# Second feed-forward layer of a decoder step: one plain pass, and seven products of combined halves for two thirds of the tokens

## The chip, the core and the metric

One inference step of a small hybrid decoder runs as one program on one core of one Trainium2 chip. The metric is the device time of one execution in microseconds. PE is the matmul engine (PEld its weight loads), DVE the vector engine, ACT the scalar engine, POOL the GpSimd engine, and SP the queue that issues most DMAs.

## What is computed

The model has 1024 channels, 1024 prompt tokens and 32 decode tokens, 1056 in all. It has two layers: a convolution module with a feed-forward layer, and stick-breaking attention with a second feed-forward layer, which the change is about:

```python
def swiglu(h, w_gate, w_up, w_down):
    return (jax.nn.silu(h @ w_gate) * (h @ w_up)) @ w_down

xp = xp + swiglu(rms_norm(xp, norm_ffn[l]), ffn_w_gate[l], ffn_w_up[l], ffn_w_down[l])
y_prompt = rms_norm(xp, final_norm)
```

The hidden width is 2816. `rms_norm` divides by the root of the mean square over the channels and multiplies by a gain per channel. Everything is float32.

## The kernel before

**Layout.** Activations lie transposed, channels on the 128 partitions and tokens along the free axis. The 1056 tokens make three token groups (`tg`) of 352, the 1024 channels eight chunks of 128 (`KC`), the 2816 hidden channels 22 chunks, and two of them a hidden group, 11 groups (`NG`).

**Split operands.** A product of float32 values is made of three matmuls on reduced-precision parts: each operand is split into a high part (`xh`, `wh`, `hh`) and a low part (`xl`, `wl`, `hl`), and high x high, high x low and low x high are added up in PSUM. So `project` (L1358) takes 8 chunks x 3 = 24 matmuls of 128x128 by 128x352 for one weight unit and one token group.

**Weights.** A unit is 128 x 1024 values (512 KB): for gate or up the 8 input chunks of one hidden chunk, for down half of the output chunks of one hidden group. A group has six units: gate, up, gate, up, and two of down. SP loads the units in the order of use into two buffers `w_raw` (`load_units`, L440; a load waits until the split two units back is done). POOL splits each (`split_units`, L605): a cast to `wh` (L613), then the subtraction to `wl` (L615), into a ring of four slots. A split waits for the load (`w_in`) and for PE (`w_done`: the unit four places back has been used).

**Order of the feed-forward layer.** The order of each engine is written out by hand. PE (`ffn`, L1485) runs gate and up of a group for both hidden chunks and the three token groups, and then the down product of the group before (`down_tile`, L1501: six matmuls into one of two PSUM buffers `DN`, 24 tiles a group). DVE (`ffn`, L1129) multiplies gate and up by the reciprocal root (`scale_by_root`, L977), gate's silu by up, makes `hl`, and adds each down tile to `x` (L1151); a down tile waits for the add two tiles back. ACT makes the silu (L796) and `hh` (L798).

**Before and behind it.** The attention output runs as 24 jobs (`OUT_JOBS`, L131: token groups 0 and 1 for each chunk, then group 2). DVE adds each job's result to `x` (L1330), and ACT and DVE sum the squares (L705, L969). After jobs 16 and 18 ACT and DVE split `x` of token groups 0 and 1 (`split_hi`, L715; `split_lo`, L971 to L973), after the last job that of group 2. Behind the layer POOL sums the squares for the final norm (`sum_squares`, L618, L625), PE reduces them (`mean_square`, L1378), DVE scales the result (`final_scale`, L1123 to L1126), and SP stores it.

Of the kernel before, what the change touches and what calls it, by code (L numbers as in the profile page):

```python
# [159 lines left out]
def build(nc, x_t, params, wstream, w_bands, conv_state, cache_kt, cache_v, page_table, bias_row, bias_dec,  # L160
# [119 lines left out]
    def tgs(tg):  # L280
        return slice(tg * TG, (tg + 1) * TG)
# [23 lines left out]
    class Norm:  # L305
        def __init__(self, name):
# [128 lines left out]
    def _(sp):  # L435
# [117 lines left out]
        for j, (u, tg) in enumerate(OUT_JOBS):  # L553
            if tg != 1 and unit < min(U_O + u + 5 + (8 if tg == 2 else 0), U_FFN1 + 2):
# [20 lines left out]
    def _(pool):  # L575
# [107 lines left out]
        dec_mask(Dec.a_mask, da_sb[0:NS, 2, :])  # L683
        for u in range(U_O + 7, U_FFN1 + 2):
            split_unit(u)

        split_units(U_FFN1 + 2, UNITS)
        sum_squares(n_fin)


    @block.scalar
    def _(act):
# [251 lines left out]
        for c in range(KC):  # L944
            split_hi(n_ffn1, "g_ffn1", c, 2)
        inv_rms(n_ffn1, 2, DN[1])
        ffn(f1, n_fin, None)


        inv_rms(n_fin, NTG - 1, B[NTG - 1])  # L950


    @block.vector
    def _(v):
# [361 lines left out]
        def dec_out():  # L1316
            v.wait_ge(Dec.o_hi, 2)
            for e in range(2):
# [4 lines left out]
                                ALU.subtract).then_inc(Dec.o_lo, 1)  # L1323

        v.wait_ge(Att.a, NATT)
        clear_ssq(n_ffn1)
        for j, (u, tg) in enumerate(OUT_JOBS):
            xt = x[:, u, tgs(tg)]
            v.wait_ge(l_o.done, l_o.base + j + 1)
            v.tensor_tensor(xt, banks[3 + j % 3][:, 0:TG], xt, ALU.add).then_inc(l_o.out, 1)  # L1330
            add_square(n_ffn1, tg, j)
            if j == max(DEC_SCORES):
                dec_max()
            elif j == max(DEC_VALUES):
                dec_out()
            elif j in (16, 18):
                for c in range(KC):
                    split_lo(n_ffn1, "g_ffn1", c, (j - 16) // 2)
        for c in range(KC):
            split_lo(n_ffn1, "g_ffn1", c, 2)  # L1340
        ffn(f1, n_ffn1, n_fin, None)
        for tg in range(1, NTG):
# [5 lines left out]
    def _(pe):  # L1348
# [460 lines left out]
```

## Time and profile before

| what | value |
|---|---|
| median of three runs | 2761.7 us (2754.06 to 2761.76) |
| the profiled execution | 2762.01 us, its span 2760.3 us |
| mean granted clock of PE over the span | 0.974 of full speed |
| busy share of the span | PE 97%, DVE 45%, POOL 34%, ACT 21% |
| chain that ended last, by engine | PE 93%, DVE 3%, the rest 1% each or less |
| its largest lines | L1368 (`project`) 60%, L1508 (`down_tile`) 17% |

A row of a timeline gives start and duration in microseconds, engine, line, operation, what is written and read, and in brackets how long the engine had been idle and what ended that. The second feed-forward layer runs from about 1987 us to about 2746 us.

### The profile page before, as it was taken

Reading aid. Unit: us, or ns where it says so; the run is one execution under the profiler, and the core shown is the slowest. Engines: PE = TensorE matmul, PEld = TensorE weight load, DVE = VectorE, ACT = ScalarE, POOL = GpSimd, SP = SyncE. Lnnn points to the kernel's source line nnn. Section 1 sums busy time; section 2 is a strip of 40 time slices with the busy share of each in tenths; the row PEclk is TensorE's granted clock in tenths of the full one; section 3 lists DMA queues with packets and bytes.
Section 4 is the critical chain, followed back from the end, with each engine's and each line's share of the span. In section 5 each row is a group of like instructions: output and inputs, shape, how many; then the busy total and the mean of one; then the engine's idle time right before and its main releaser. Section 6 shows DMA issues by size and latency. Waiting matters only on the chain.

```text
span 2760.3 us, 42885 instructions
## 1 busy us (share of the span) xinstructions
PE 2679.5 (97%) x17140; PEld 2637.1 (96%) x17140; DVE 1245.4 (45%) x2019; ACT 580.3 (21%) x1067; POOL 948.6 (34%) x687
## 2 busy tenths in 40 slices
PE   6999799999999999999999999999999999999998
PEld 6999598999999999999998999999899999999997
DVE  7566554333333333362255888611523333333336
ACT  4000433000000000041023888501210000000002
POOL 3232032322222222263223666504422222222224
PEclk9999899999999999999999999977899999999999
DMA  4334310111111111124325444333211111111111
GB/s 160 101 97 110 128 46 25 61 46 46 47 46 47 46 46 47 46 97 173 92 102 175 108 107 108 98 122 130 69 46 46 47 46 47 46 46 47 46 47 63
DMA packets 118990, 210.76 MB, mean 76 GB/s; under 512 B 33667, under 2 KB 77059, under 8 KB 118564
## 3 DMA queue, kind: packets, MB, share of 16 engines
q1 hardware_dynamic: 92356, 175.97, 21.4%
q10 hardware_dynamic: 26464, 32.29, 3.4%
q8 instruction: 135, 2.21, 0.3%
q14 instruction: 35, 0.29, 0.0%
HBM read 168.84 MB, written 39.39 MB: 75 GB/s over the span
## 4 chain that ended last, share of the span: by engine, by line
PE 93%; DVE 3%; ACT 1%; issue 1%; POOL 1%; DMA 1%; ACTq 0%; DVEq 0%; POOLq 0%; SPq 0%
PE bank L1368 60%; PE bank L1508 17%; PE bank L1614 5%; PE bank L1424 2%; PE bank L1598 2%; PE bank L1682 1%; PE bank L1585 1%; DVE xl L973 1%; PE bank L1586 1%; PE bank L1644 1%; POOL ssq L625 1%; DVE x L1126 0%; PE bank L1452 0%; PE bank L1588 0%; DMA u_ph<-u_phases 0%
## 5 line engine op out<-in xcount | busy, mean ns | idle before, releaser
L1368 PE MATMUL bank<-xh,wh 128*128 128x352 f32 x3456 | 1136.1, 329 | 44.0 <-DVE xl L973 18.1
L1368 PE MATMUL bank<-xh,wl 128*128 128x352 f32 x3456 | 1122.5, 325 | 0.0
L1368 PE MATMUL bank<-xl,wh 128*128 128x352 f32 x3456 | 1122.0, 325 | 0.0
L1368 PEld LDWEIGHTS bank<-xh,wh 128*128 128x128 f32 x3456 | 660.5, 191 | 52.5 <-issue 35.1
L613 POOL CAST wh<-w_raw 128x1024 fp32r<-128x1024 f32 x180 | 190.0, 1056 | 1506.9 <-PE bank L1368 1335.2
L1368 PEld LDWEIGHTS bank<-xl,wh 128*128 128x128 f32 x3456 | 661.6, 191 | 1.1 <-issue 0.2
L1368 PEld LDWEIGHTS bank<-xh,wl 128*128 128x128 f32 x3456 | 660.1, 191 | 0.0
L979 DVE TENSOR_TENSOR bank<-bank,rstd 128x352 f32<-128x352 f32 x312 | 150.3, 528 | 713.4 <-PE bank L1368 713.4
L615 POOL TENSOR_TENSOR wl<-w_raw,wh 128x1024 fp32r<-128x1024 f32 x180 | 450.6, 2503 | 14.4
L1508 PE MATMUL bank<-hh,wh 128*128 128x352 f32 x1056 | 343.1, 325 | 2.4 <-DVE x L1184 2.2
L1508 PE MATMUL bank<-hl,wh 128*128 128x352 f32 x1056 | 340.2, 322 | 0.0
L1508 PE MATMUL bank<-hh,wl 128*128 128x352 f32 x1056 | 339.8, 322 | 0.0
L1151 DVE TENSOR_TENSOR x<-bank,x 128x352 f32<-128x352 f32 x480 | 251.8, 524 | 181.2 <-PE bank L1508 181.2
L796 ACT ACTIVATE sg<-bank 128x352 f32<-128x352 f32 x132 | 61.5, 466 | 1175.2 <-DVE bank L979 1175.2
L1508 PEld LDWEIGHTS bank<-hh,wh 128*128 128x128 f32 x1056 | 198.8, 188 | 4.9 <-DVE x L1184 4.0
L1508 PEld LDWEIGHTS bank<-hl,wh 128*128 128x128 f32 x1056 | 199.0, 188 | 0.4
L1508 PEld LDWEIGHTS bank<-hh,wl 128*128 128x128 f32 x1056 | 198.9, 188 | 0.0
L1614 PE MATMUL bank<-at_sb,v_sb 128*128 128x128 f32 x1152 | 156.6, 279 | 0.4 <-DVE at_sb L1284 0.4
L1614 PEld LDWEIGHTS bank<-at_sb,v_sb 128*128 128x128 f32 x1152 | 142.0, 191 | 5.5 <-DVE at_sb L1284 0.6
L705 ACT ACTIVATE sq<-x 128x352 f32<-128x352 f32 x96 | 47.4, 495 | 244.1 <-DVE x L1330 159.0
L1201 DVE SCALAR_TENSOR_TENSOR stage<-bank,rstd 128x352 f32<-128x352 f32 x72 | 37.7, 523 | 133.0 <-PE bank L1368 128.5
L1145 DVE TENSOR_TENSOR hl<-bank,hh 128x352 fp32r<-128x352 f32 x132 | 69.3, 525 | 59.7 <-ACT hh L798 59.5
(160 smaller groups left out, 2403.6 us busy)
## 6 DMA issues: line engine op xcount, KB each, us to landing
w_raw<-wstream SPq DMA_DIRECT2D x196, 512.0 KB, 3.5
k_sb<-k_split SPq DMA_DIRECT2D x32, 256.0 KB, 4.0
kp<-cache_kt SPq DMA_DIRECT2D x16, 512.0 KB, 3.4
vp<-cache_v SPq DMA_DIRECT2D x16, 512.0 KB, 4.6
cv<-x_t ACTq DMA_DIRECT2D x3, 1408.0 KB, 13.5
x<-x_t SPq DMA_DIRECT2D x3, 1408.0 KB, 10.8
k_t<-stage ACTq DMA_DIRECT2D x8, 528.0 KB, 2.7
y_t<-x SPq DMA_DIRECT2D x24, 176.0 KB, 1.8
```

What stands on the lines that cost most here:

```text
L613: pool.tensor_copy(wh[:, slot], w_raw[:, r]).then_inc(w_hi, 1)
L615: pool.tensor_tensor(wl[:, slot], w_raw[:, r], wh[:, slot].bitcast(F32), ALU.subtract)\
L705: act.activation(sq[:, j % 2], tile, ACT.Square).then_inc(n.sq, 1)
L796: act.activation(sg[:, jj % 2], A[jj % 3][:, 0:TG], ACT.Silu).then_inc(f.silu, 1)
L979: return v.tensor_tensor(bank[:, 0:TG], bank[:, 0:TG], rstd[:, tgs(tg)], ALU.mult)
L1145: v.tensor_tensor(hl[:, slot, tgs(tg)], B[jj % 3][:, 0:TG], hh[:, slot, tgs(tg)].bitcast(F32), ALU.subtract).then_inc(f.lo, 1)
L1151: v.tensor_tensor(x[:, c, tgs(tg)], DN[n % 2][:, 0:TG], x[:, c, tgs(tg)], ALU.add).then_inc(f.add, 1)
L1368: mm = pe.matmul(out, a[:, slot, w], b[:, k, tgs(tg)], start=(k == 0 and i == 0), stop=(k == KC - 1 and i == 2))
L1424: mm = pe.matmul(DN[half][:, g * MP:(g + 1) * MP], bands[:, half, g * SHIFTS + n].rearrange("p q j -> p (q j)"), u_ph[:, c % 2, half * HAL ...
L1508: mm = pe.matmul(DN[n % 2][:, 0:TG], a[:, s + c // 4, w], b[:, 2 * parity + kk, tgs(tg)], start=first, stop=(kk == 1 and i == 2))
L1598: mm = pe.transpose(TB[g % 2][:, cols], s_sb[g % NZ][:, cols], ident[:])
L1614: mm = pe.matmul(out, v_sb[:, seg.low + b, DH * e:DH * e + P], at_sb[:, g % AT_TILES, seg.off + b * P:seg.off + (b + 1) * P], start=(g % P ...
```

## The change

Token group 0 goes through the layer first, in a pass of its own ("narrow"): per hidden group four units of gate and up and two of down, with 352 tokens. Then the weights are read again for token groups 1 and 2 together ("wide"). There gate and up of a hidden group are each a 2x2 block product: two hidden chunks (128 each) by two halves of the input channels (512 each) by two token groups. Instead of eight block products seven are made (Strassen's scheme in Winograd's form), of weights and of `x` combined by sums and differences, each 4 chunks x 3 = 12 matmuls:

- The combinations of `x` (`mix_x`, with `scale_x`, `mixed_hi`, `mixed_lo`, `wide_hi`, `wide_lo`) are made by ACT and DVE during the narrow pass, their high and low parts kept in `xc`, which takes the place of `xh` and `xl`.
- The combinations of weights (`combine_step`, four instructions of 128x512 per pair of units) are made by DVE in the raw buffers, of which there are now four, and in `s_two`, `s_three`, `s_four`. POOL splits a pair into four slots, in halves (`split_pair`): the first slot from raw halves, the second to fourth after all four combinations.
- DVE joins the seven products (`step` in `wide_group`), PE waits for some of these steps, and the down adds of the group before stand between them.
- Only token group 0 is split at job 16 of the attention output. DVE sums the squares of the final norm, those of token group 0 in wide groups 1 to 4.

The diff, cut to its core:

```diff
+PRODS, ACT_STEPS, DVE_STEPS = 14, 10, 26
...
+SPLIT_ORDER = [("x", c) for c in range(KC)] + \
+              [(b, k) for k in range(HALF_K) for b in ("T4", "T2", "T1", "T3")] + \
+              [(b, k) for b in ("B11", "B21", "B22") for k in range(HALF_K)]
+B_AT = {"B11": (0, 1), "B21": (HALF_K, 1), "B22": (HALF_K, 2)}
+PRODUCTS = (("B11", 0, 0), ("T4", 0, 1), ("T2", 1, 0), ("T1", 1, 1), ("T3", 2, 0), ("B21", 2, 1), ("B22", 3, 0))
+GATE_BANKS, UP_BANKS = (0, 1, 2, 3), (4, 5, 0, 1)
...
+RAW_WIDE = 6 * NG - 2
...
+        def load_raw(r, index, slots):
+            sp.wait_ge(w_split, RAW + U_FFN1 + slots)
+            sp.dma_start(raws[r % 4], wstream[U_FFN1 + index]).then_inc(w_in[r % 4], 16)
+        load_raw(0, 0, -1)
+        load_raw(1, 1, 0)
+        sp.wait_ge(Dec.o_lo, 2)
+        load_raw(2, 2, 0)
+        load_raw(3, 3, 0)
+        for g in range(NG):
+            r, first = raw_narrow(g), stream_of(g)
+            for i in range(6 if g else 4):
+                if r + i >= 4:
+                    load_raw(r + i, first + i, r + i - 3)
+        for g in range(NG):
+            r, slots, first = raw_wide(g), slots_wide(g), stream_of(g)
+            for i, (index, until) in enumerate(((0, -2), (2, -2), (1, 0), (3, 0))):
+                load_raw(r + i, first + index, slots + until)
+            for i in range(2):
+                load_raw(r + 4 + i, (first + 4 if g else stream_of(NG)) + i, slots + 4)
+        for i in range(2):
+            load_raw(raw_wide(NG) + i, stream_of(NG) + i, slots_wide(NG) - 2)
...
+        def split_part(slot, cols, source, last):
+            part = wh[:, slot % RING, cols]
+            pool.tensor_copy(part, source).then_inc(w_hi, 1)
+            splits[0] += 1
+            pool.wait_ge(w_hi, splits[0])
+            ins = pool.tensor_tensor(wl[:, slot % RING, cols], source, part.bitcast(F32), ALU.subtract)
+            if last:
+                ins.then_inc(w_split, 1)
+        def split_pair(r, slot, pair):
+            a, b = raws[r % 4], raws[(r + 1) % 4]
+            low, high = slice(0, KC // 2 * P), slice(KC // 2 * P, KC * P)
+            raw_landed(r)
+            raw_landed(r + 1)
+            pool.wait_ge(w_done, slot + 2)
+            split_part(slot, low, a[:, low], False)
+            split_part(slot, high, b[:, high], True)
+            pool.wait_ge(Wide.combined, 4 * (pair + 1))
+            pool.wait_ge(w_done, slot + 3)
+            split_part(slot + 1, low, s_two[:], False)
+            split_part(slot + 1, high, b[:, low], True)
+            pool.wait_ge(w_done, slot + 4)
+            split_part(slot + 2, low, s_three[:], False)
+            split_part(slot + 2, high, a[:, high], True)
+            pool.wait_ge(w_done, slot + 5)
+            split_part(slot + 3, low, s_four, True)
...
-            elif j in (16, 18):
+            if j in (16, 18):
                 inv_rms(n_ffn1, (j - 16) // 2, Z[(j - 16) // 2])
+            if j == 16:
                 for c in range(KC):
-                    split_hi(n_ffn1, "g_ffn1", c, (j - 16) // 2)
-        for c in range(KC):
-            split_hi(n_ffn1, "g_ffn1", c, 2)
+                    split_hi(n_ffn1, "g_ffn1", c, 0)
         inv_rms(n_ffn1, 2, DN[1])
...
+            wide_step(g, 0, 0, s1, banks[GATE_BANKS[0]][:, 0:TG], ACT.Copy)
+            wide_step(g, 1, 5, sg22, banks[UP_BANKS[1]][:, 0:TG], ACT.Silu)
+            wide_step(g, 2, 6, lnv[:], banks[GATE_BANKS[3]][:, 0:TG], ACT.Silu)
+            wide_step(g, 3, 7, sg11, banks[GATE_BANKS[0]][:, 0:TG], ACT.Silu)
+            wide_step(g, 4, 9, sg12, banks[GATE_BANKS[2]][:, 0:TG], ACT.Silu)
+            act.wait_ge(Wide.prod, PRODS * g + 8)
+            wide_step(g, 5, 2, s1, banks[UP_BANKS[0]][:, 0:TG], ACT.Copy)
...
+        def mixed_lo(k, first):
+            for n, block in ((5, "T4"), (4, "T2"), (2, "T1"), (3, "T3"))[first:first + 2]:
+                v.wait_ge(n_ffn1.hi, SPLIT_ORDER.index((block, k)) + 1)
+                v.tensor_tensor(xc[:, wide_tile(block, 1, k)], x_mix[n],
+                                xc[:, wide_tile(block, 0, k)].bitcast(F32), ALU.subtract).then_inc(n_ffn1.ready, 1)
...
+        def combine_step(pair, n):
+            g, up = pair // 2, pair % 2
+            r = raw_wide(g) + 2 * up
+            a, b = raws[r % 4], raws[(r + 1) % 4]
+            low, high = slice(0, KC // 2 * P), slice(KC // 2 * P, KC * P)
+            if n == 0:
+                for i in (r, r + 1):
+                    v.wait_ge(w_in[i % 4], 16 * (i // 4 + 1 + (U_FFN1 // 2 if i % 4 < 2 else 0)))
+                v.wait_ge(w_split, RAW + U_FFN1 + slots_wide(g) + (4 if up else -2))
+                v.tensor_tensor(s_three[:], a[:, low], b[:, low], ALU.subtract).then_inc(Wide.combined, 1)
+                return
+            v.wait_ge(Wide.combined, 4 * pair + n)
+            if n == 1:
+                v.tensor_tensor(b[:, low], b[:, low], b[:, high], ALU.add).then_inc(Wide.combined, 1)
+            elif n == 2:
+                v.tensor_tensor(s_two[:], b[:, low], a[:, low], ALU.subtract).then_inc(Wide.combined, 1)
+            else:
+                v.tensor_tensor(s_four, a[:, high], s_two[:], ALU.subtract).then_inc(Wide.combined, 1)
...
+            for n in range(4):
+                combine_step(2 * g + 1, n)
+            a, b, c, e = (banks[i][:, 0:TG] for i in GATE_BANKS)
+            gate22, up22 = banks[UP_BANKS[1]][:, 0:TG], c
+            step(s2, b, s1, ALU.add, prod=3, act=1)
+            step(s3, b, s1, ALU.add, prod=5)
+            step(gate22, c, s3, ALU.add, after=2)
+            step(e, e, s3, ALU.add)
+            step(gate22, gate22, root[1], ALU.mult, after=3)
+            step(e, e, root[0], ALU.mult, after=4)
+            step(a, a, root[0], ALU.mult, prod=6)
+            step(c, c, s2, ALU.add, prod=7)
+            step(c, c, root[1], ALU.mult, after=8)
...
+            step(c, c, s2, ALU.add, prod=14)
+            add_down(0)
+            step(c, c, root[1], ALU.mult, after=20)
+            add_down(1)
+            step(c, c, sg12, ALU.mult, after=21)
+            add_down(2)
+            hidden_lo(1, 1, up22, 7)
+            add_down(3)
+            hidden_lo(1, 0, e, 8)
+            add_down(4)
+            hidden_lo(0, 0, a, 9)
+            add_down(5)
+            hidden_lo(0, 1, c, 10)
+            for n in range(6, 16):
+                add_down(n)
+                if g + 1 < NG and n < 10:
+                    combine_step(2 * g + 2, n - 6)
...
+        for block, k in late:
+            wide_lo(block, k)
...
+        for g in range(NG):
+            wide_group(g)
+            if 1 <= g <= KC // 2:
+                for c in (2 * g - 2, 2 * g - 1):
+                    add_square(n_fin, 0, c)
...
+                wide_add_down(NG - 1, KC * t + c)
+                if t:
+                    final_scale(0, c)
...
-        pe.wait_ge(l_o.out, l_o.base + 6 + len(OUT_JOBS) - 1)
-        ffn(f1, U_FFN1, n_ffn1, n_fin, late_ffn1)
-        mean_square(n_fin, NTG - 1, B[NTG - 1], NTG * KC)
+        pe.wait_ge(l_o.out, l_o.base + 6 + len(OUT_JOBS))
...
+        def wide_pair(g, up, slot):
+            bank_of = dict(zip("abce", (banks[i][:, 0:TG] for i in (UP_BANKS if up else GATE_BANKS))))
+            steps, turned = DVE_STEPS * g, ACT_STEPS * g
+            for n, (block, part, half) in enumerate(PRODUCTS):
+                out = bank_of["aebcbac"[n]]
+                if half == 0:
+                    unit_ready(slot + part)
+                if n == 0:
+                    if not up:
+                        wait_count(pe, Wide.dve, steps)
+                elif n == 1 and up:
+                    pe.wait_ge(Wide.dve, steps + 2)
+                elif n == 2 and up:
+                    pe.wait_ge(Wide.act, turned + 2)
+                elif n == 3 and up:
+                    pe.wait_ge(Wide.act, turned + 4)
+                elif n == 4:
+                    pe.wait_ge(Wide.dve, steps + (10 if up else 1))
+                elif n == 5:
+                    pe.wait_ge(Wide.act, turned + (6 if up else 1))
+                elif n == 6:
+                    pe.wait_ge(Wide.dve, steps + (12 if up else 3))
+                for k in range(HALF_K):
+                    if g == 0 and not up:
+                        pe.wait_ge(n_ffn1.ready, SPLIT_ORDER.index((block, k)) + 1)
+                    w = slice((HALF_K * half + k) * P, (HALF_K * half + k + 1) * P)
+                    hi, lo = xc[:, wide_tile(block, 0, k)], xc[:, wide_tile(block, 1, k)]
+                    for i, (weights, data) in enumerate(((wh, hi), (wh, lo), (wl, hi))):
+                        mm = pe.matmul(out, weights[:, (slot + part) % RING, w], data,
+                                       start=(n < 4 and k == 0 and i == 0), stop=(k == HALF_K - 1 and i == 2),
+                                       skip_group_check=True)
+                        if half == 0 and k == 0 and i == 0:
+                            mm.then_inc(w_done, 1)
+                mm.then_inc(Wide.prod, 1)
...
+        for g in range(NG):
+            slot = U_FFN1 + raw_narrow(g)
+            narrow_gate_up(g, slot)
+            if g:
+                narrow_down(g - 1, slot + 4)
+        pe.wait_ge(f1.lo, f1.hidden + 2 * NG + 3)
+        for g in range(NG):
+            slot = U_FFN1 + slots_wide(g)
+            wide_pair(g, False, slot)
+            wide_pair(g, True, slot + 4)
+            if g:
+                wide_down(g - 1, slot + 8)
+            else:
+                narrow_down(NG - 1, slot + 8)
+        wide_down(NG - 1, U_FFN1 + slots_wide(NG))
+        mean_square(n_fin, 2, banks[2], 3 * KC)
```

Here `raw_landed` waits for a load, `hidden_lo` makes `hl`, `add_down` adds a down tile to `x`, and `down_products` is the former `down_tile` for given columns. `narrow_gate_up` and `narrow_down` do for one token group what `gate_up` and `down` did for three. At narrow group 10 the first four `combine_step` stand behind the adds of chunks 2 to 5.

## Rows read from the trace of the kernel before

**Rows 1.** Busy time by stretch, second feed-forward layer; engine: busy us (instructions)
```profile
core 0: us, PE busy (x) PEld busy (x) DVE busy (x) ACT busy (x) POOL busy (x), PEclk, DMA share, GB/s
2050.00:2150.00 100.00, 100.00 (x630) 99.99 (x629) 33.32 (x67) 9.60 (x21) 32.14 (x20) 1.00 0.14 44
2150.00:2250.00 100.00, 100.00 (x630) 99.97 (x629) 38.93 (x76) 6.81 (x15) 29.82 (x17) 1.00 0.17 53
```
**Rows 2.** PE's waits from 2060 us to the end: total, times, longest
```profile
PE bank L1380 <- POOL ssq L625: 5.1, 2, 4.9
```
**Rows 3.** DVE's timeline, end of a gate and up, and two adds of down tiles
```profile
2287.02 0.52 DVE L1151 TENSOR_TENSOR x<-bank,x 128x352 f32<-128x352 f32 x1
2287.46 0.52 DVE L1141 TENSOR_TENSOR bank<-bank,sg 128x352 f32<-128x352 f32 x1
2287.98 0.53 DVE L1151 TENSOR_TENSOR x<-bank,x 128x352 f32<-128x352 f32 x1
...
2299.46 0.53 DVE L1151 TENSOR_TENSOR x<-bank,x 128x352 f32<-128x352 f32 x1 [0.43 <-PE bank L1508]
2300.42 0.52 DVE L1151 TENSOR_TENSOR x<-bank,x 128x352 f32<-128x352 f32 x1 [0.43 <-PE bank L1508]
```
**Rows 4.** POOL's timeline, first group of the layer
```profile
2026.49 1.04 POOL L613 CAST wh<-w_raw 128x1024 fp32r<-128x1024 f32 x1 [0.32 <-PE bank L1368]
2027.61 2.41 POOL L615 TENSOR_TENSOR wl<-w_raw,wh 128x1024 fp32r<-128x1024 f32 x1
2030.33 1.04 POOL L613 CAST wh<-w_raw 128x1024 fp32r<-128x1024 f32 x1 [0.31 <-PE bank L1368]
```
**Rows 5.** Timelines of PE and DVE in the attention output
```profile
1953.64 11.01 DVE L973 SCALAR_TENSOR_TENSOR xl<-x,par,xh 128x352 fp32r<-128x352 f32 x8 [0.98 <-ACT xh L716]
1965.23 0.63 PE L1368 MATMUL bank<-xh,wh 128*128 128x352 f32 x1 [2.73 <-DVE x L1330]
1969.85 6.96 DVE L973 SCALAR_TENSOR_TENSOR xl<-x,par,xh 128x352 fp32r<-128x352 f32 x8
1977.40 0.40 PE L1368 MATMUL bank<-xh,wh 128*128 128x352 f32 x1 [2.75 <-DVE x L1330]
```
**Rows 6.** PE by 1 us stretches: busy us (matmuls), granted clock, DMA share, GB/s
```profile
1964.00:1965.00 1.00, 0.00 (x0) 1.00 0.80 205
1965.00:1966.00 1.00, 0.77 (x3) 0.50 0.71 287
1967.00:1968.00 1.00, 1.00 (x5) 0.50 0.00 0
1968.00:1969.00 1.00, 1.00 (x6) 0.79 0.00 0
1969.00:1970.00 1.00, 1.00 (x9) 1.00 0.00 0
...
1978.00:1979.00 1.00, 1.00 (x7) 0.83 0.09 33
1981.00:1982.00 1.00, 1.00 (x5) 0.50 0.00 0
1982.00:1983.00 1.00, 1.00 (x7) 0.96 0.00 0
```
**Rows 7.** DMA issues from 1990 us on: size each, median us to landing
```profile
w_raw<-wstream SPq DMA_DIRECT2D x61, 512.0 KB, 3.5
```
**Rows 8.** Low parts on DVE beside splits on POOL: timelines; durations min/median/max in ns
```profile
1955.11 1.11 POOL L600 CAST wh<-w_raw 128x1024 fp32r<-128x1024 f32 x1 [0.17 <-PE bank L1368]
1955.24 1.35 DVE L973 SCALAR_TENSOR_TENSOR xl<-x,par,xh 128x352 fp32r<-128x352 f32 x1
1956.30 2.56 POOL L602 TENSOR_TENSOR wl<-w_raw,wh 128x1024 fp32r<-128x1024 f32 x1
1956.52 2.71 DVE L973 SCALAR_TENSOR_TENSOR xl<-x,par,xh 128x352 fp32r<-128x352 f32 x1
...
L973 DVE SCALAR_TENSOR_TENSOR xl<-x,par,xh x96: 570/581/2729, 425.0 to 1994.4; 128x352 fp32r<-128x352 f32 x96
```
**Rows 9.** DVE and ACT by line and shape: busy us, mean ns; L969: min/median/max ns
```profile
L1031 DVE TENSOR_TENSOR c_odd<-bank,w_band 128x512 f32<-128x512 f32 x8 | 5.5, 692 | 11.1 <-PE bank L1424 11.1
L979 DVE TENSOR_TENSOR bank<-bank,rstd 128x352 f32<-128x352 f32 x312 | 150.3, 528 | 713.4 <-PE bank L1368 713.4
L969 DVE TENSOR_TENSOR ssq<-ssq,sq x48: 508/526/2765, 369.2 to 1988.4; 128x352 f32<-128x352 f32 x48
L796 ACT ACTIVATE sg<-bank 128x352 f32<-128x352 f32 x132 | 61.5, 466 | 1175.2 <-DVE bank L979 1175.2
```
**Rows 10.** POOL by line and shape: busy us, mean ns
```profile
L655 POOL TENSOR_TENSOR s_first<-ssq,s_first 128x512 f32<-128x512 f32 x16 | 20.5, 1280 | 33.9 <-DVE ssq L1276 33.9
L629 POOL MEMSET q_dec<- 128x512 f32 x1 | 0.5, 529 | 0.0
```
**Rows 11.** The tail: timelines of DVE and POOL; DVE by line: mean ns
```profile
2738.55 0.53 DVE L1184 TENSOR_TENSOR x<-bank,x 128x352 f32<-128x352 f32 x1 [0.43 <-PE bank L1508]
2738.01 13.15 POOL L625 TENSOR_TENSOR ssq<-ssq,sq 128x352 f32<-128x352 f32 x11
L1126 DVE SCALAR_TENSOR_TENSOR x<-x,par,rstd 128x352 f32<-128x352 f32 x24 | 16.0, 721 | 0.0
```

More of the change, by code:

```diff
@@ L305, in build, with __init__ @@
     class Norm:
[L306 removed]
+        def __init__(self, name, split=True):
             self.sq = sem(name + "_sq")
@@ L553, in _ @@
         for j, (u, tg) in enumerate(OUT_JOBS):
-            if tg != 1 and unit < min(U_O + u + 5 + (8 if tg == 2 else 0), U_FFN1 + 2):
+            if tg != 1 and unit < min(U_O + u + 5 + (8 if tg == 2 else 0), U_FFN1):
                 load_unit(unit)
@@ new lines, in _, with wide_step, hidden_tile @@
+        for g in range(NG):
+            narrow(g)
+        for block in ("B21", "B22"):
+            for k in range(HALF_K):
+                wide_hi(block, k)
+        s1 = xg[:, 0]
+        sg11, sg12, sg22 = ssq[:, tgs(1)], ssq[:, tgs(2)], sg_more[:]
+        def wide_step(g, n, dve, out, source, function):
+            act.wait_ge(Wide.dve, DVE_STEPS * g + dve)
+            act.activation(out, source, function).then_inc(Wide.act, 1)
+        def hidden_tile(g, unit, t):
+            return hh1[:, 2 * ((NG + g) % 2) + unit, t * TG:(t + 1) * TG]
@@ L953, in _ @@
+        table(LN_EXP_SET)
+        inv_rms(n_fin, 0, banks[0])
+        for t in range(2):
+            for c in range(KC):
+                act.wait_ge(f1.add, f1.outs + 2 + KC * NG + 16 * (NG - 1) + KC * t + c + 1)
+                square(n_fin, KC * (t + 1) + c, x[:, c, tgs(t + 1)])
+                if t and c == KC // 2:
+                    inv_rms(n_fin, 1, banks[1])
+        inv_rms(n_fin, 2, banks[2])
     @block.vector
@@ L1335, in _, with narrow_add @@
                 dec_out()
-            elif j in (16, 18):
+            if j == 16:
                 for c in range(KC):
[L1338 to L1341, printed above, removed]
+                    split_lo(n_ffn1, "g_ffn1", c, 0)
+        def narrow_add(g, c):
+            n = KC * g + c
+            v.wait_ge(f1.down, f1.outs + n + 2)
+            v.tensor_tensor(x[:, c, tgs(0)], DN[n % 2][:, 0:TG], x[:, c, tgs(0)], ALU.add).then_inc(f1.add, 1)
@@ new lines, in narrow_lo @@
+        def narrow_lo(g, cc):
+            n, tile = 2 * g + cc, 2 * (g % 2) + cc
+            v.wait_ge(f1.hi, f1.hidden + n + 3)
+            v.tensor_tensor(hl1[:, tile, 0:TG], B[cc][:, 0:TG], hh1[:, tile, 0:TG].bitcast(F32), ALU.subtract)\
+             .then_inc(f1.lo, 1)
+        late = [(b, k) for b in ("B21", "B22") for k in range(HALF_K)]
+        for g in range(NG):
+            narrow_scale(g, 0)
+            narrow_gate(g, 0)
+            narrow_lo(g, 0)
+            if g in range(2, 10, 2):
+                mixed_lo(g // 2 - 1, 0)
+            narrow_scale(g, 1)
+            if g:
+                narrow_add(g - 1, 0)
+            narrow_gate(g, 1)
+            if g:
+                narrow_add(g - 1, 1)
+            narrow_lo(g, 1)
+            for c in range(2, KC if g else 2):
+                narrow_add(g - 1, c)
+                if g == NG - 1 and c < 6:
+                    combine_step(0, c - 2)
+            if g in range(1, 9, 2):
+                mix_x(g // 2)
+            elif g in range(2, 10, 2):
+                mixed_lo(g // 2 - 1, 2)
+            elif g == 9:
+                for k in range(HALF_K):
+                    wide_lo("B11", k)
@@ new lines, in down_products @@
+        def down_products(slot, tile, columns, c, n, release):
+            pe.wait_ge(f1.add, f1.outs + n + 1)
+            first = True
+            for kk in range(2):
+                w = slice(((c % 4) * 2 + kk) * P, ((c % 4) * 2 + kk + 1) * P)
+                for i, (a, b) in enumerate(((wh, hh1), (wh, hl1), (wl, hh1))):
+                    mm = pe.matmul(DN[n % 2][:, 0:TG], a[:, (slot + c // 4) % RING, w], b[:, tile + kk, columns],
+                                   start=first, stop=(kk == 1 and i == 2))
+                    if first and release:
+                        mm.then_inc(w_done, 1)
+                    first = False
+            mm.then_inc(f1.down, 1)
@@ new lines, in narrow_gate_up @@
+        def narrow_gate_up(g, slot):
+            for cc in range(2):
+                for i in range(2):
+                    unit_ready(slot + 2 * cc + i)
+                pe.wait_ge(f1.lo, f1.hidden + 2 * g + cc + 2)
+                project((slot + 2 * cc) % RING, 0, A[cc], None, True, (n_ffn1.ready, 0) if g + cc == 0 else None)
+                project((slot + 2 * cc + 1) % RING, 0, B[cc], f1.up, True)
+                if g + cc == 0:
+                    mean_square(n_ffn1, 2, DN[1], len(OUT_JOBS))
@@ new lines, in narrow_down, with wide_down @@
+        def narrow_down(g, slot):
+            pe.wait_ge(f1.lo, f1.hidden + 2 * g + 5)
+            if g == 0:
+                pe.wait_ge(n_ffn1.ln, 3)
+            for c in range(KC):
+                if c % 4 == 0:
+                    unit_ready(slot + c // 4)
+                down_products(slot, 2 * (g % 2), slice(0, TG), c, KC * g + c, c % 4 == 0)
+        def wide_down(g, slot):
+            pe.wait_ge(Wide.dve, DVE_STEPS * (g + 1))
+            for n in range(16):
+                c, t = (n // 2, n % 2) if g < NG - 1 else (n % KC, n // KC)
+                if n % KC == 0 if g < NG - 1 else n == 0 or n == 4:
+                    unit_ready(slot + c // 4)
+                release = n % KC == 0 if g < NG - 1 else n in (0, KC + 4)
+                down_products(slot, 2 * ((NG + g) % 2), slice(t * TG, (t + 1) * TG), c, KC * NG + 16 * g + n, release)
+                if g == NG - 1 and n == 2:
+                    mean_square(n_fin, 0, banks[0], KC)
+                elif g == NG - 1 and n == KC + 3:
+                    mean_square(n_fin, 1, banks[1], 2 * KC)
```

195 lines of the change are left out of this document (182 added, 13 removed).

## The prediction

> **What bounds the layer now.** I read the busy time by stretch first, then PE's waits, then the timelines of DVE and POOL. In the second feed-forward layer PE is busy 100% at 2.4 GHz, 630 matmuls in each 100 us, with DVE at 33 to 39% and POOL near 30% [rows 1]: a matmul costs 0.159 us. From 2060 us to the end PE waits 5.1 us in all, in the tail [rows 2]. So the layer lasts as long as its matmuls, and a removed one is worth 0.159 us as long as no other engine enters the chain. DVE starts an instruction every 0.44 to 0.53 us (0.49 taken; 0.53 where it needs the one before), and a down tile of six matmuls comes every 0.955 us [rows 3]. POOL splits a unit of weights in 1.04 + 0.08 + 2.40 + 0.11 = 3.63 us; asked for one every 24 matmuls (3.84 us), it still waits for PE [rows 4].
>
> **Removed.** Gate and up of two token groups took 192 matmuls per hidden group and take 168: 24 x 11 x 0.159 = **-42.0 us**. The matmuls of the narrow pass and of the down product stay as many as they were.
>
> **Start.** In the attention output PE idles 2.73 and 2.75 us while DVE makes eight low parts each for token groups 0 and 1 [rows 5], and after each idle the granted clock is 0.50 (1.2 GHz) for about 3.4 us [rows 6], which costs another 1.7. The splits of group 1 leave this place: -4.45. PE now waits for the last output's add (0.53 plus the signal): +0.6. Net **-3.85 us**. The low parts of group 2 lay beside matmuls and were free.
>
> **Narrow pass.** PE takes a unit per 3.81 us, POOL makes one per 3.63. The weights are read a second time; a load lands in 3.5 us [rows 7], and SP issues it when the split four units back is done, some 11 us ahead: hidden. SP issues them in the order of use, with nothing else behind them before the outputs. The mixing of x adds 36 DVE instructions with two SBUF operands (0.58 us alone). Such an instruction waits until POOL's running one ends (1.35 us in all behind a cast, 2.71 behind a subtraction), and POOL's next one grows by 0.07 to 0.16 [rows 8]: 36 x 0.15 = 5.4 us of the 66 x 0.18 = 12 that POOL has spare. DVE itself has half of each 22.9 us group free. **0 us**, covered by POOL's spare time; rival 3 is what it costs without.
>
> **Wide pass.** Here the added waits form a ring. For each pair of units DVE makes four combinations (128x512 each), and POOL waits for all four before it splits the pair's second slot. The buffers of the sums are single, so DVE's combinations for the up pair wait until POOL has split all four slots of the gate pair. They stand at the head of DVE's group, and queued behind them is the first step, `s2 = b + s1`, for which PE waits before its fifth product, T3.
> Prices first. A DVE instruction of 512 columns takes 0.69, and whether the second source is in PSUM or in SBUF makes no difference at 352 (0.528 and 0.526) [rows 9]. Of a half unit on POOL the subtraction of 512 columns has a row, 1.28. No row has the cast: it lies between 0.52, half of 1.04, and 0.68; a memset of that size takes 0.53 [rows 10]. I take 0.61, nearer to a fixed start plus half the columns as the subtractions show it, so 0.61 + 0.08 + 1.28 + 0.11 = 2.08 a half, between 1.82 (half of 3.63) and 2.2.
> The ring, from E, the end of the gate pair's fourth combination: POOL's slots two and three and the half slot four are five halves, 10.35 us with the signal. Then the up pair's four combinations, while POOL goes on to the up pair's first slot, which waits for nothing. Alone they would take 2.8. Beside POOL each but the first waits for one POOL instruction [rows 8]: 0.69, the rest of a cast held back about 0.5, 0.56, a subtraction, 0.56, a cast, 0.56 make 4.75, which I take as it is nearest to those rows. Then `s2`, 0.6. PE may start T3 at E + 15.7.
> PE's own way from E: the gate pair's combinations stand between adds 6 to 9 of the down product before. Two PSUM buffers let PE run two tiles ahead, so its last tile ends at E + 0.49 + 4 x 0.955 = E + 4.4; then four products of 12 matmuls, 7.6: E + 12.0. So **PE stalls 3.7 us in each group**, between 0.5 (halves at 1.82, combinations at 2.8) and 4.8 (halves at 2.2, combinations at 5.3). Both idles of 2.7 us brought 3.4 us at 1.2 GHz [rows 6], so +1.7 with each stall, between 0 and 3.4.
> Weighed against a rule: in the row a DVE instruction with two SBUF operands lengthens POOL's by 0.16 us at most. The Trainium skill (SBUF — State Buffer, "SBUF: two separate sides") says that whichever of the two starts first holds the shared ports for its whole instruction and the other is blocked fully. By that rule the four combinations would take 5.3 us instead of 4.75, and the time would be some 6 us more.
> DVE paces the down product, too. Behind the last product it has 0.75 us of backlog and 14 instructions up to add 6, then add and combination by turns, 1.15 to 1.2 us against 0.955 per tile. E comes 11.7 us after the last product and the last tile ends at 16.1 instead of 15.26: +0.85 in nine groups.
> Sums. Groups 2 to 10: 9 x (3.7 + 1.7 + 0.85) = **+56.3**. Group 0: the combinations stand in a narrow down product (+0.4), E is 0.3 before PE's start, and eight late low parts on DVE hold POOL 1.2 longer, so T3 may start at E + 17.0: a stall of 9.1, clock 1.7, **+11.2**. Group 1: only eight narrow tiles lie in between, so E is 3.0 after PE's start: 3.0 + 15.7 - 7.6 = 11.1, clock 1.7, **+12.8**. Squares of the final norm in groups 1 to 4, two DVE instructions with two SBUF operands each: **+1**. ACT's ten instructions of 0.47 [rows 9] per group lie beside PE.
>
> **Tail.** The sums of squares move from POOL to DVE: an add, a scaling and a sum for each of the last eight tiles, 1.5 us against 0.955. In return POOL's chain (13.15 us for eleven sums) and the scalings at 0.72 beside it are gone [rows 11]. From the last 16 tiles to the end I count 8 x 1.0 + 8 x 1.5 + 0.5 + 16 x 0.5 + 2.3 = 30.8; now it is 2760.3 - 2738.55 + 9 x 0.955 = 30.3 [rows 11]. **0 us**, between -3 and +5.
>
> **Sum**: -42.0 - 3.85 + 56.3 + 11.2 + 12.8 + 1 = +35.5. The profiled execution took 2762.0 us, 0.3 over the median, so 2797. All good ends together give about 2745, all bad ones 2830.
>
> **Rivals.**
> 1. The stall is there, but POOL is seldom in the way or the clock holds. With combinations at 2.8 the stalls are 1.95, 7.35 and 9.35. With the clock lost in groups 0 and 1 alone: -45.85 + 0.4 + 9.05 + 11.05 + 9 x 2.8 + 1 = +1, **2763**; lost everywhere 2778; with contention but no loss in groups 2 to 10, 2782. For it: no row shows a stall under 2 us that lost the clock. Against: both of 2.7 us did [rows 6].
> 2. Faster: the ring closes in time. Place: PE before T3. Price: half units at 1.82 and free combinations make 9.1 + 2.8 + 0.6 = 12.5, a stall of 0.5; groups 0 and 1 then lose 7.9 and 9.6, nine groups 0.5 + 0.85: -45.85 + 17.5 + 12.2 + 1 = -15, **2747**. It decides once a group loses under 2 us in all. For: no row splits half a unit, so a price in proportion is possible. Against: POOL's 512 columns take 1.28, not 1.20 [rows 10], and nothing holds POOL back while DVE combines.
> 3. POOL falls behind in the narrow pass: if each mixing instruction stops POOL for its whole 0.58, 20.9 us meet 12 spare: 2797 + 9 = **2806**, more with a clock loss. Against: POOL's instructions grow by 0.16 at most [rows 8].
>
> **How the numbers follow.** The forecast, 2785 to 2812, has 0.52. Rival 1: 0.18, of which 0.10 within 0.3% (8.3 us, about what a measurement of this kernel can tell from no change) and 0.08 slower. Rival 2: 0.13. Rival 3: 0.10. What I don't see: 0.07, as 0.02 faster, 0.02 same, 0.03 slower. So slower 0.73, same 0.12, faster 0.15. The range 2757 to 2816 leaves out what is faster (0.15) and some 0.04 above.
>
> **What the profile will show.** If I am right: 264 fewer matmuls; the narrow pass without idles, 22.9 us a group; in the wide pass an idle of PE of 3 to 4 us per group that ends on DVE's `s2`; before it combinations of 0.7 to 2 us, as POOL lets them; a clock of 0.50 for some us behind each; a group every 48 us. A group in under 44 us, or no idle before T3, makes the ring wrong. Idles in the narrow pass that end on POOL make rival 3 right, a clock of 1.00 behind the stalls rival 1.

## The result and the profile after

The changed kernel took 2798.5 us (median of four runs, 2795.98 to 2801.78), the kernel before, measured beside it, 2757.88 us (four runs, 2751.68 to 2761.76): a ratio of 1.0142, with a 95% interval of 1.0123 to 1.0161. It is slower by 1.4%, with 264 matmuls less. The profiled execution is the longest of the four, 2801.78 us.

The page of the changed kernel, its span, PE's row and the granted clock in 40 slices:

```profile
span 2800.0 us, 42240 instructions
PE 2668.2 (95%) x16876; PEld 2616.4 (93%) x16876; DVE 1437.2 (51%) x2271; ACT 596.0 (21%) x1109; POOL 1305.9 (47%) x1014
PEclk9999899999999999999999999886999989999998
```

Before there were 17,140 matmuls, so the change does what it says. What it saves is lost in the slices from 2240 us on. PE's waits from 1950 us to the end (total, times, longest) say where; before, only the tail had any from 2060 us on [rows 2].

```profile
PE bank L2144 <- DVE xg L1665: 39.8, 10, 6.1
PE bank L2144 <- issue: 8.9, 1, 8.9
...
PE bank L2144 <- POOL wl L788: 2.8, 1, 2.8
PE bank L2157 <- DVE x L1653: 1.7, 1, 1.7
```

L2144 is the matmul of the seven products and L1665 the step that joins them, here always the first, `s2` (it lies in the buffer `xg`). Group 1 waits 6.11 us for it and groups 2 to 10 wait 33.7 in nine times, 3.74 each. The 8.9 us is the same wait in group 0: no releaser is shown for it, but T3, the fifth product, starts there 0.11 us after `s2` ends (2250.89 and 2251.00).

Busy time by stretch (columns as in [rows 1]), the narrow pass and eight wide groups:

```profile
2010.00:2242.00 232.00, 232.00 (x1449) 230.56 (x1447) 152.22 (x207) 34.83 (x77) 207.42 (x123) 1.00 0.41 128
2300.00:2700.00 400.00, 369.82 (x2207) 365.41 (x2206) 233.29 (x417) 41.32 (x93) 287.72 (x270) 0.96 0.19 66
```

In the narrow pass PE is busy 100%, though POOL is busy 89%. Its groups of 144 matmuls come every 22.94 us (the same tile at 2092.26 and, three groups on, at 2161.09), 0.159 each as in [rows 1]. In the wide pass PE is idle for 30.2 of 400 us.

How one wide group gets there is seen best from DVE's timeline (start, duration), from the fourth combination of a gate pair to `s2`:

```profile
2523.33 0.68 DVE L1577 TENSOR_TENSOR q_dec<-w_raw,s_two 128x512 f32<-128x512 f32 x1
...
2533.90 0.97 DVE L1569 TENSOR_TENSOR s_three<-raw_more 128x512 f32<-128x512 f32 x1 [4.74 <-POOL wl L788]
2534.90 1.67 DVE L1573 TENSOR_TENSOR raw_more<-raw_more 128x512 f32<-128x512 f32 x1
2536.60 0.98 DVE L1575 TENSOR_TENSOR s_two<-raw_more 128x512 f32<-128x512 f32 x1
2537.61 1.63 DVE L1577 TENSOR_TENSOR q_dec<-raw_more,s_two 128x512 f32<-128x512 f32 x1
2539.17 0.51 DVE L1665 TENSOR_TENSOR xg<-bank,xg 128x352 f32<-128x352 f32 x1
```

The same stretch on POOL:

```profile
2524.08 0.61 POOL L785 CAST wh<-s_two 128x512 fp32r<-128x512 f32 x1 [8.71 <-DVE q_dec L1577]
2524.77 1.30 POOL L788 TENSOR_TENSOR wl<-s_two,wh 128x512 fp32r<-128x512 f32 x1
...
2532.49 1.28 POOL L788 TENSOR_TENSOR wl<-q_dec,wh 128x512 fp32r<-128x512 f32 x1
2533.71 0.61 POOL L785 CAST wh<-raw_more 128x512 fp32r<-128x512 f32 x1
2534.40 1.62 POOL L788 TENSOR_TENSOR wl<-raw_more,wh 128x512 fp32r<-128x512 f32 x1
2535.96 1.07 POOL L785 CAST wh<-raw_more 128x512 fp32r<-128x512 f32 x1
2537.11 1.59 POOL L788 TENSOR_TENSOR wl<-raw_more,wh 128x512 fp32r<-128x512 f32 x1
```

And PE around the end of it:

```profile
2535.94 0.32 PE L2144 MATMUL bank<-xc,wl 128*128 128x352 f32 x1
2539.83 0.92 PE L2144 MATMUL bank<-xc,wh 128*128 128x352 f32 x2 [3.57 <-DVE xg L1665]
```

The ring of the prediction is there, link by link. The gate pair's fourth combination ends at E = 2524.01. POOL makes five halves until 2533.77. DVE, idle for 4.74 us, then makes the up pair's four combinations until 2539.24, and `s2` behind them. PE goes on with T3 at 2539.83, E + 15.8, while it had stopped at 2536.26, E + 12.3. The combinations and POOL's next two halves stretch each other: an instruction of 0.69 us takes 0.97 to 1.67, a cast of 0.61 takes 1.07, a subtraction of 1.28 takes 1.6.

PE by stretches of 1 us behind this stall (busy, matmuls, granted clock, DMA share, GB/s):

```profile
2538.00:2539.00 1.00, 0.00 (x0) 1.00 0.12 49
2540.00:2541.00 1.00, 1.00 (x4) 0.50 0.00 0
2542.00:2543.00 1.00, 1.00 (x5) 0.51 0.00 0
2543.00:2544.00 1.00, 1.00 (x8) 1.00 0.00 0
```

After the stall PE runs at 1.2 GHz for 3 to 3.4 us in groups 2 to 10, as in [rows 6]; in groups 0 and 1, with stalls of 8.94 and 6.11 us, for 5.3 us. With both losses `s2` comes every 47.98 us (group 1 at 2298.13, group 10 at 2729.94), where 264 matmuls at 0.159 us are 41.97.

### The profile page after: what moved, and what is told of

Read it like the earlier page. It is cut to its first block, busy times and chain, and to the rows that moved or that the text cites. A ratio compares the mean times of both kernels' runs of the same rounds, so it can differ in the third digit from the quotient of the medians.

```text
span 2800.0 us, 42240 instructions
## 1 busy us (share of the span) xinstructions
PE 2668.2 (95%) x16876; PEld 2616.4 (93%) x16876; DVE 1437.2 (51%) x2271; ACT 596.0 (21%) x1109; POOL 1305.9 (47%) x1014
## 4 chain that ended last, share of the span: by engine, by line
PE 81%; DVE 10%; POOL 5%; issue 2%; ACT 1%; DMA 1%; ACTq 0%; DVEq 0%; POOLq 0%; SPq 0%
PE bank L1764 46%; PE bank L1904 8%; PE bank L2144 7%; PE bank L2010 5%; PE bank L2157 3%; POOL wl L788 3%; PE bank L1820 3%; PE bank L1994 2%; DVE x L1653 1%; PE bank L2078 1%; DVE bank L1665 1%; PE bank L1981 1%; POOL wh L785 1%; PE bank L1982 1%; DVE xl L1181 1%
## 5 line engine op out<-in xcount | busy, mean ns | idle before, releaser
L1764 PE MATMUL bank<-xh,wh 128*128 128x352 f32 x2752 | 909.6, 331 | 41.3 <-DVE xl L1181 17.4
L1764 PE MATMUL bank<-xl,wh 128*128 128x352 f32 x2752 | 896.6, 326 | 0.0
L1764 PE MATMUL bank<-xh,wl 128*128 128x352 f32 x2752 | 896.0, 326 | 0.0
L1764 PEld LDWEIGHTS bank<-xh,wh 128*128 128x128 f32 x2752 | 528.5, 192 | 50.2 <-issue 33.7
L1764 PEld LDWEIGHTS bank<-xh,wl 128*128 128x128 f32 x2752 | 527.8, 192 | 0.0
L2144 PE MATMUL bank<-xc,wh 128*128 128x352 f32 x1232 | 312.0, 337 | 51.6 <-DVE xg L1665 39.8
L706 POOL TENSOR_TENSOR wl<-w_raw,wh 128x1024 fp32r<-128x1024 f32 x116 | 296.0, 2552 | 9.3
L2144 PEld LDWEIGHTS bank<-xc,wh 128*128 128x128 f32 x1232 | 227.0, 200 | 54.9 <-issue 51.6
L2144 PE MATMUL bank<-xc,wl 128*128 128x352 f32 x616 | 205.7, 334 | 0.0
L788 POOL TENSOR_TENSOR wl<-raw_more,wh 128x1024 fp32r<-128x1024 f32 (+1 forms) x88 | 168.0, 1909 | 7.0
L788 POOL TENSOR_TENSOR wl<-w_raw,wh 128x1024 fp32r<-128x1024 f32 (+1 forms) x88 | 167.6, 1905 | 7.0
```

The source lines that it names most:

```text
L706: pool.tensor_tensor(wl[:, slot], w_raw[:, r], wh[:, slot].bitcast(F32), ALU.subtract)\
L788: ins = pool.tensor_tensor(wl[:, slot % RING, cols], source, part.bitcast(F32), ALU.subtract)
L1764: mm = pe.matmul(out, a[:, slot, w], b[:, k, tgs(tg)], start=(k == 0 and i == 0), stop=(k == KC - 1 and i == 2))
L2144: mm = pe.matmul(out, weights[:, (slot + part) % RING, w], data, start=(n < 4 and k == 0 and i == 0), stop=(k == HALF_K - 1 and i == 2), s ...
```

## The experiments

**1. The first step put ahead of the combinations.** In `wide_group` three combinations go behind `s2` and the fourth behind the third step, so that `s2` no longer stands in line behind work that waits for POOL:

```diff
-            for n in range(4):
-                combine_step(2 * g + 1, n)
...
             step(s2, b, s1, ALU.add, prod=3, act=1)
+            for n in range(3):
+                combine_step(2 * g + 1, n)
             step(s3, b, s1, ALU.add, prod=5)
             step(gate22, c, s3, ALU.add, after=2)
+            combine_step(2 * g + 1, 3)
```

> The same instructions as the changed kernel, in another order on DVE: in each wide group the step s2, for which PE waits before T3, comes ahead of the up pair's combinations, three of which follow it and the fourth stands behind gate22. Theory A (the stall is s2 queued behind combinations that wait for POOL): the idles before T3 go in groups 2 to 10 (9 x 3.7, and 1.7 each for the clock, about 49 us); group 0's idle of 8.9 shrinks to about 2.7, since s2 then still stands behind eight late low parts, and of group 1's two idles only the first, 2.8, stays. About 2798 - 63 = 2735 us, some 0.99 of the kernel before. Theory B (PE waits at T3 for the weights, POOL being too slow for seven split slots): the idles stay and end on POOL instead, 2785 to 2800.

Measured: 2735.71 us (2731.91 to 2737.2) beside 2760.62 of the kernel before, ratio 0.9911 (0.9894 to 0.9927). PE's waits at the seven products, and eight groups by busy time:

```profile
PE bank L2145 <- POOL wl L788: 5.5, 2, 2.8
PE bank L2145 <- issue: 2.6, 1, 2.6
```

```profile
2300.00:2700.00 400.00, 399.97 (x2487) 396.00 (x2486) 260.71 (x484) 45.56 (x101) 313.40 (x293) 1.00 0.20 72
```

No wait is left in groups 2 to 10, the clock stays at 2.4 GHz and a group takes 42.5 us on average (`s2` of group 2 at 2320.66, of group 10 at 2660.47). Group 1 keeps two idles on POOL, 2.83 and 2.68 us, where one was expected. The combinations still run beside POOL and are still stretched (0.98, 1.66 us): contention alone costs nothing as soon as nothing waits behind it. In the changed kernel a group takes 47.85 us between the same two places (2347.14 and 2729.94). So 5.4 us of a group were the place of four instructions in DVE's queue: 3.7 of stall and, as the rest, about 1.7 of clock.

**2. POOL held back.** POOL waits for the up pair's four combinations before it splits the pair's first slot, which needs none of them:

```diff
             pool.wait_ge(w_done, slot + 2)
+            if pair % 2:
+                pool.wait_ge(Wide.combined, 4 * (pair + 1))
             split_part(slot, low, a[:, low], False)
```

> One wait more than in the changed kernel: POOL begins the up pair's first slot only when DVE has made the up pair's four combinations. So they run without POOL beside them. Theory A (POOL's instructions hold DVE's up): they take 2.8 us instead of 5.3, each stall before T3 falls from 3.7 to about 1.3; about 25 us less from that, and up to 17 more if a stall of 1.3 leaves the clock at 2.4 GHz: 2756 to 2774. If the combinations are long for another reason they stay at 5.3 and the time at 2798 or a little more.

Measured: 2754.96 us (2750.15 to 2760.71), ratio 0.998 (0.9969 to 0.999). DVE's timeline, with POOL silent from 2502.35 to 2505.52:

```profile
2502.48 0.70 DVE L1571 TENSOR_TENSOR s_three<-raw_more 128x512 f32<-128x512 f32 x1 [4.72 <-POOL wl L788]
...
2504.67 0.69 DVE L1579 TENSOR_TENSOR q_dec<-raw_more,s_two 128x512 f32<-128x512 f32 x1
2505.28 0.52 DVE L1667 TENSOR_TENSOR xg<-bank,xg 128x352 f32<-128x352 f32 x1
```

PE's waits and the same eight groups:

```profile
PE bank L2146 <- DVE xg L1667: 15.4, 10, 3.9
...
2300.00:2700.00 400.00, 388.53 (x2410) 383.35 (x2409) 238.02 (x467) 44.31 (x100) 299.83 (x291) 1.00 0.20 73
```

Alone the four take 2.9 us instead of 5.3, so 2.4 us of each stall was contention between DVE and POOL. Nine stalls of some 1.28 us are left ((15.4 - 3.9) / 9), and behind these the clock stays at 1.00. The profiled execution is the shortest of the ten, with a mean clock of 0.974 where the others have 0.970 to 0.973, so that the clock held behind every stall there too isn't shown. A wait *added* to POOL, which has time to spare, brings some 43 us.

**3. PE kept busy in the stall.** Before PE waits for `s2` it makes 20 matmuls whose results are not used (3.2 us, in a PSUM buffer that is free then):

```diff
                 elif n == 4:
+                    if not up:
+                        for i in range(20):
+                            pe.matmul(banks[4][:, 0:TG], ...)
                     pe.wait_ge(Wide.dve, steps + (10 if up else 1))
```

> The changed kernel with 20 matmuls more per gate pair (their result is not used), put before PE's wait for T3, where PE idles 3.7 us: 3.2 us of work in that gap. Theory A (each stall also costs 1.7 us of half clock): in groups 2 to 10 the clock stays at 2.4 GHz, T3 starts at the same point of the ring, so 9 x 1.7 = 15 us less, about 2783, with 220 matmuls more. If the clock cost nothing: 2798 as before. If the added work delays T3: more than 2798, up to 35 us more.

Measured: 2780.83 us (2777.36 to 2783.64), ratio 1.007 (1.0053 to 1.0087). PE's waits, and the eight groups:

```profile
PE bank L2148 <- DVE xg L1665: 12.1, 11, 4.8
...
2300.00:2700.00 400.00, 395.81 (x2454) 390.85 (x2453) 247.72 (x447) 42.69 (x97) 292.72 (x274) 1.00 0.20 69
```

With 220 matmuls *more* the kernel is 17.7 us shorter than the changed one. The ring is untouched, its four combinations take 5.4 us as before (2429.49 to 2434.88 in one group), but the granted clock stays at 1.00, and a group takes 46.3 us on average (`s2` of groups 2 and 10 at 2341.47 and 2712.10) instead of 47.85. The clock is a cost of its own, about 1.5 us a group by this run and 1.7 by the first.

**4. The attention output with its old work.** Eight DVE instructions like the removed low parts are put back behind job 18 of the attention output; what they write is written again later:

```diff
+            elif j == 18:
+                for c in range(KC):
+                    v.scalar_tensor_tensor(out=xl[:, c, tgs(1)], in0=x[:, c, tgs(1)], ...)
```

> The changed kernel with eight DVE instructions more behind job 18 of the attention output, of the form and size of the low parts of token group 1 that the change took from that place (their result is not used). The idle of 2.75 us in front of a later output job and the 3.4 us at half clock behind it come back: the layer starts about 4.4 us later after the first idle than in the changed kernel. If other work hides them there, no idle.

Measured, one run: 2797.83 us. PE's timeline at the start of the layer in the kernel before, then from the first idle on in the changed kernel and in this one:

```profile
1986.78 0.32 PE L1368 MATMUL bank<-xh,wh 128*128 128x352 f32 x1
```

```profile
1969.65 0.63 PE L1764 MATMUL bank<-xh,wh 128*128 128x352 f32 x1 [2.85 <-DVE x L1584]
1987.42 0.40 PE L1764 MATMUL bank<-xh,wh 128*128 128x352 f32 x1 [0.66 <-issue]
```

```profile
1962.70 0.63 PE L1768 MATMUL bank<-xh,wh 128*128 128x352 f32 x1 [2.71 <-DVE x L1584]
1974.85 0.40 PE L1768 MATMUL bank<-xh,wh 128*128 128x352 f32 x1 [1.47 <-DVE x L1584]
1984.23 0.40 PE L1768 MATMUL bank<-xh,wh 128*128 128x352 f32 x1 [1.51 <-issue]
```

The stretch from the end of the first idle to the start of the layer, 96 matmuls, is 17.8 us and becomes 21.5: +3.8 (before: 21.6, from 1965.23 to 1986.78). Not all of that is the added work's. PE runs at 1.2 GHz for 6.1 us behind the first idle here, for 3.3 in the changed kernel; in the second and third experiment, which lack the added work, it does so for 6.0 and 6.2 us, and the stretch takes 18.9 and 19.0. Compared with these the added work costs 2.5 to 2.6 us: an idle of 1.47 (2.75 was expected) and 0.85 more at the start of the layer. Behind the 1.47 the clock stays at 1.00, so the expected 3.4 us at half clock didn't come back.

**5. The first groups too.** On top of the first experiment, group 0's combinations come earlier in the narrow pass, and those for group 1 change places with the low parts of group 0's hidden values:

```diff
+            if g == NG - 1:
+                combine_step(0, 0)
+                combine_step(0, 1)
             narrow_scale(g, 1)
...
+                if g:
+                    hidden_lo(*hidden[n - 2])
+                else:
+                    combine_step(2, n - 2)
```

> The reordered kernel of the first call, with the gate pair's combinations made earlier at the two places where the wide pass starts: two of group 0's ahead of the last narrow scaling, and group 1's behind adds 2 to 5 (the low parts of the hidden tiles follow later). Theory A (what is left in groups 0 and 1 is the same ring, started too late): group 1's wait for POOL of 2.8 and the half clock behind it go, of group 0's 2.6 and 2.7 about 2 in all; 5 to 7 us less than the reordered kernel's 2735.7, about 2730. If POOL's speed alone sets these waits, they stay: 2735.

Measured: 2733.45 us (2730.81 to 2734.94), ratio 0.9897 (0.988 to 0.9915), not told apart from the first experiment's 0.9911 (0.9894 to 0.9927). Its waits at the seven products:

```profile
PE bank L2149 <- issue: 2.9, 1, 2.9
PE bank L2149 <- DVE hl L1673: 2.0, 1, 2.0
```

The waits for POOL are gone, but a wait for the low parts that now come later has taken their place, and group 0's wait stays. Of 8.1 us 4.9 are left: a small gain at most.

**6. The first experiment without the saving.** In its order, 12 matmuls whose results are not used are added to each pair, 264 in all, so that PE does as many as with eight products:

```diff
                 elif n == 4:
+                    for i in range(12):
+                        pe.matmul(banks[3 if up else 4][:, 0:TG], ...)
```

> The reordered kernel with 12 matmuls more in each pair (result not used), as many as the eighth block product would take: 264 in all. Where PE has no idle left before T3, each must cost its 0.159 us: 264 x 0.159 = 42 us, less some 4 where groups 0 and 1 still idle, so 2735.7 + 38 to 42 = 2774 to 2778, slower than the kernel before. In the changed kernel 220 matmuls more, in its idles, cost nothing. If some other engine sets the pace of the reordered kernel, the added matmuls cost clearly less than 38.

Measured: 2772.91 us (2766.95 to 2778.89), ratio 1.0037 (1.0025 to 1.0049); the eight groups:

```profile
2300.00:2700.00 400.00, 400.00 (x2496) 397.48 (x2494) 240.46 (x445) 41.21 (x93) 293.12 (x277) 1.00 0.19 69
```

Against the first experiment that is 0.0126 of 2760 us, +35 (the spans of the profiled executions differ by 44): where PE has no idle, a removed matmul brings about what [rows 1] say, 42 us for 264, as the added ones also fill some 3.5 us of the idles of groups 0 and 1 (8.1 us there, 4.6 here). Without that saving the rest of the change, two passes with combinations and joins, would be slower than before by 0.37%.

## Why the prediction was right

The forecast was +35.5 us and the profiled execution came out 39.8 longer (by the medians it is 40.6). 4.4 of that lies ahead of the change's place (the first idle of [rows 5] ended at 1965.23 before and at 1969.65 here; in the other runs of this code it ended between 1957.6 and 1968.0). From there to the end it is 830.35 us against 795.07, +35.3. By its steps:

- **Removed, -42.0**: 264 matmuls, as many as named; the sixth experiment gives 35 to 44 for as many.
- **Start, -3.85**: -3.8 by the two traces (21.55 us and 17.77 from the first idle to the layer). The fourth experiment bears out 2.5 of it, as idle; the 1.7 for the clock stands in the trace before [rows 6], but did not return with the work.
- **Narrow pass, 0**: held. A group takes 22.94 us (forecast 22.9). Rival 3 fell: beside the mixing POOL still waits for PE. DVE's mixing, then POOL beside it:

```profile
2037.94 1.16 DVE L1543 TENSOR_TENSOR xc<-sg_more,xc 128x352 fp32r<-128x352 f32 x1
2039.03 1.35 DVE L1543 TENSOR_TENSOR xc<-ssq,xc 128x352 fp32r<-128x352 f32 x1
```

```profile
2038.96 1.05 POOL L785 CAST wh<-w_raw 128x1024 fp32r<-128x1024 f32 x1 [0.24 <-PE bank L1764]
2040.09 2.55 POOL L788 TENSOR_TENSOR wl<-w_raw,wh 128x1024 fp32r<-128x1024 f32 x1
```

- **The ring, 3.7 + 1.7 a group**: 3.74 of stall, and 1.5 to 1.7 of clock. Two sizes in it were off and offset each other. A half on POOL takes 1.93 us (0.61 for the cast, as taken, and 1.28, but the next cast starts 0.05 before the recorded end), so the five halves took 9.8 instead of 10.35. The contended combinations took 5.3 instead of 4.75. So it is in part luck that E + 15.7 for T3 came out at E + 15.8.
- **The rule weighed there**: the runs side with the Trainium skill (SBUF — State Buffer, "SBUF: two separate sides"), by which the combinations take 5.3: it is 5.34 here. In the other price two things failed. It let the first combination go free, which already takes 0.97 us beside a cast; and it carried over the lengthening of POOL's instructions, 0.07 to 0.16, from [rows 8], while beside 512 columns it is 0.3 to 0.46. That is less than the other's whole 0.69, but each of POOL's instructions began here when DVE's was already under way (2534.40 beside 2533.90 to 2534.87), so these rows don't measure a whole block.
- **DVE as the pace of the down product, +0.85 a group**: mostly wrong. DVE's backlog behind the last product was overrated: E came 11.0 us after the last product (forecast 11.7), and its 16 tiles took 15.54 us (2512.89 to 2528.43) against 15.28, so +0.26.
- **Squares, +1**: they lengthen the stalls of the groups behind them, 3.96 to 4.01 us in groups 2 to 5 against 3.50 to 3.57 in groups 6 to 10, some 1.8 in all. This lies inside the 47.98 us.
- **Group 0, +11.2**: 8.94 of stall and 2.6 of clock, since PE runs at 1.2 GHz until 2256.26, longer than the 3.4 us of [rows 6]. **Group 1, +12.8**: about right, but in two idles, since T2 already waits for the pair's second slot on POOL:

```profile
2251.00 0.92 PE L2144 MATMUL bank<-xc,wh 128*128 128x352 f32 x2 [8.94 <-issue]
2287.07 0.96 PE L2144 MATMUL bank<-xc,wh 128*128 128x352 f32 x2 [2.84 <-POOL wl L788]
2298.79 0.92 PE L2144 MATMUL bank<-xc,wh 128*128 128x352 f32 x2 [6.11 <-DVE xg L1665]
```

T3 starts at 2298.79, 15.7 us after this group's E (2283.09), as forecast. PE began the pair at 2280.24 and would have come to T3 at 2287.84 (+7.6): 11.0 us late (forecast 11.1), and the clock behind it, again 2.6. The clock lost behind the first idle delays nothing more, since it lies ahead of the second wait.

- **Tail, 0**: +3.0, inside its bounds. From the last 16 tiles to the end it is 33.3 us (2766.69 to 2800.0), where 30.8 was counted and 30.3 stood before. An unpriced wait is in it: DVE's first sum of squares waits for ACT, an add stands behind it, and PE waits 1.7 us for that add.

```profile
2771.97 0.53 DVE L1177 TENSOR_TENSOR ssq<-ssq,sq 128x352 f32<-128x352 f32 x1 [2.66 <-ACT sq L841]
2772.41 0.52 DVE L1653 TENSOR_TENSOR x<-bank,x 128x352 f32<-128x352 f32 x1
```

Summed from these: -42.0 - 3.8 + 9 x (47.98 - 41.97) + 8.9 + 11.0 + 2.6 and 1.7 of clock behind groups 0 and 10 + 3.0 = +35.5, of +35.3. The clock behind group 1 lies inside the nine groups.

**Rivals 1 and 2** describe what the second and first experiments made. With POOL out of the way the stall shrank to 1.28 us and the clock held in the profiled execution, 2755 us by the median (2763 had been worked out for rival 1, with 1.95 us and two clock losses). Rival 2's closed ring needed no cheaper POOL, only `s2` in another place.

## What to carry to other kernels

Fewer operations on the busiest engine shorten a kernel only as far as that engine doesn't start to wait: follow each new wait round its ring (the loop of engines that wait for one another), and price the instructions that stand behind it in the same queue. In an engine's order of work, put the step that the bound engine waits for ahead of those that wait for a third engine: here the same instructions in another order are worth 63 us. And a stall costs its length plus what the clock may lose after it, so it pays to shorten stalls even where they can't be removed.

## What was not expected of the hardware

- The length of an idle alone doesn't tell whether the clock falls. In the wide pass of the seven traces of kernels with the change, no idle of 2.1 us or less was followed by 1.2 GHz, the nine of 1.1 to 1.5 us of the second experiment among them. Of ten idles of 2.6 to 2.9 us six were, of nineteen of 3.5 to 4.0 us eighteen. The one exception of these is in the fourth experiment (first fence), and in the first experiment 2.83 and 2.68 us in group 1 lost nothing (second fence, for 2.68). What decides is not shown.

```profile
2632.81 0.57 PE L2148 MATMUL bank<-xc,wh 128*128 128x352 f32 x2 [3.52 <-DVE xg L1669]
2632.00:2636.00 4.00, 3.19 (x20) 1.00 0.00 0
```

```profile
2283.77 0.40 PE L2145 MATMUL bank<-xc,wh 128*128 128x352 f32 x1 [2.68 <-POOL wl L788]
2283.00:2287.00 4.00, 3.23 (x20) 1.00 0.03 8
```

- DVE and POOL beside each other cost more at 512 columns than at 352: POOL's cast grows by 0.46 us and its subtraction by 0.3 beside instructions of 0.69 us, DVE's own four from 2.9 to 5.3 us in all.
